# Three attentions rewritten: a Newton step for the reciprocal, the mask or bias added on VectorE, the row sums on TensorE, and the turns of q and k inside the loop

## The edit

In all three attentions:

- The mask (DA, MLA) or the bias (GQA) is no longer added by a matmul. VectorE adds it while it takes the maximum, in one instruction per query tile, and writes the negated scores to SBUF.
- The reciprocal on VectorE is replaced: ScalarE makes exp(2d) as a guess beside tanh(d), GpSimd adds 1, and VectorE makes two instructions of a Newton step. The square moves behind the turn and takes the place of ScalarE's copy out of PSUM.
- The row sums are no longer a by-product of ScalarE's square. TensorE multiplies each block of turned weights a second time, with a column of ones.
- q and k are turned inside the loop, a step or two ahead of use. Scores, turns of q and k, and turns of weights share three PSUM banks.
- DA turns and multiplies all 16 matrices instead of 8 combined ones and combines after the product, head by head inside the loop; its norm's squares are taken there too, and its gain is applied with the next turn.
- GQA's keys and values are reversed by a matmul with the anti-diagonal, where before the bias was; its bias comes by four DMAs instead of two.

The diff's core, with removed lines left out (the functions before stand above):

```diff
             def attention(a, groups):
                 nm = a.name
...
+                aq, ak, am, aw, ap, av = (S(f"{nm}_{x}") for x in
+                                          ("qT_made", "kT_made", "max_made", "w_made", "pT_made", "values_made"))
                 pe.wait_ge(S(f"{nm}_rows_ready"), 1)
...
+                for s, v in bank_free[4]:
+                    pe.wait_ge(s, v)
+                count = [0]
+                def bank():
+                    count[0] += 1
+                    return 5 + count[0] % 3
+                def pair(j):
                     free = [(aq, j + 1)] + ([(ak, j + 1)] if j < a.nkt else [])
...
+                    b = aux((nm, "qk", j), free, bank())
                     for t in range(TT):
                         i = pe.transpose(PS[0:a.rows, b, t * P:(t + 1) * P], a.qsrc(t, j), ident)
...
+                        o = PS[0:a.rows, b, T + t * P:T + (t + 1) * P]
+                        if j < a.nkt and a is gqa:
+                            i = pe.matmul(o, a.ksrc(t, j), anti, start=True, stop=True)
+                        elif j < a.nkt:
+                            i = pe.transpose(o, a.ksrc(t, j), ident)
                     i.then_inc(aux_full, 1)
...
                 def scores(s):
                     qt, kt, r0, r1 = a.place(s)
...
+                    b = aux((nm, "s", s), [(am, 2 * s + 2)], bank())
                     pe.wait_ge(aq, qt + 1)
                     pe.wait_ge(ak, kt + 1)
                     for t, c, n in a.segs:
...
+                        i = pe.matmul(PS[:, b, c:c + n], a.qT[r0:r1, qt, t * P:(t + 1) * P], a.kT[r0:r1, kt, 0:n],
+                                      start=True, stop=True)
                     i.then_inc(aux_full, 1)
...
+                def turn_weights(s):
+                    pe.wait_ge(aw, s + 1)
+                    b = aux((nm, "p", s), [(ap, s + 1)], bank())
                     for n, (_, _, c) in enumerate(a.blocks):
                         i = pe.transpose(PS[:, b, n * P:(n + 1) * P], a.S[:, s, c:c + P], ident)
                     i.then_inc(aux_full, 1)
...
+                def values(s):
+                    pe.wait_ge(ap, s + 1)
+                    h = s // 2 if a is da else s
+                    if a is da and s % 2 == 0 and h >= 2:
+                        pe.wait_ge(S("da_o_read"), 2 * (h - 1))
+                    for t in range(TT):
+                        ks = [(n, kt) for n, (qt, kt, _) in enumerate(a.blocks) if qt == t]
+                        if a is da:
+                            c = (2 * t + s % 2) * a.e
+                            o = PS[:, h % 3, c:c + a.e]
+                        else:
+                            c = h * a.e
+                            o = PS[:, 2 * t + c // 512, c % 512:c % 512 + a.e]
+                        for n, kt in ks:
+                            w = a.PT[:, s % a.ring, n * P:(n + 1) * P]
+                            pe.matmul(o, w, a.v(kt, h), start=(kt == 0), stop=(n == ks[-1][0]))
+                            i = pe.matmul(PS[:, den_bank(a, h), 2 * s + t:2 * s + t + 1], w, ones, start=(kt == 0), stop=(n == ks[-1][0]))
+                    i.then_inc(av, 1)
+                if a is gqa:
+                    b = aux((nm, "v"), [(S("v_turned"), 1)], bank())
+                    for t in range(TT):
+                        i = pe.matmul(PS[:, b, t * T:(t + 1) * T], anti,
+                                      gqkv[:, t, (GQA_H + GQA_KV) * GQA_DH:(GQA_H + 2 * GQA_KV) * GQA_DH], start=True, stop=True)
+                    i.then_inc(aux_full, 1)
+                for s in range(a.nsub + 5):
+                    for j in new_pairs(a, s) if s < a.nsub else ():
+                        pair(j)
                     if s < a.nsub:
                         scores(s)
...
+                    if 0 <= s - 3 < a.nsub:
+                        turn_weights(s - 3)
+                    if s == 5:
+                        for g in groups:
+                            acc_ready(g)
+                        if a is gqa:
+                            pe.wait_ge(S("v_turned"), 1)
+                    if s >= 5:
+                        values(s - 5)
+                ao = S(f"{nm}_o_read")
+                acc_free[groups[-1]] = acc_free[groups[-1] - 1] = [(ao, 2 * DA_H if a is da else 2)]
+                bank_free[4] = [(ao, 2 * DA_H if a is da else 2)]
...
             def attention(a):
                 nm = a.name
...
                 w_all = P * len(a.blocks)
...
+                def soft(s):
+                    act.wait_ge(S(f"{nm}_twice_made"), s + 1)
+                    if s >= 4:
+                        act.wait_ge(S(f"{nm}_w_made"), s - 3)
+                    for t, c, w in a.segs:
+                        cp.activation(a.hb[:, s % 4, c:c + w], a.S[:, s, c:c + w], ACT.Exp, scale=-2.0,
+                                      bias=twice[:, s, t:t + 1]).then_inc(S(f"{nm}_guess_made"), 1)
+                    act.wait_ge(S(f"{nm}_guess_made"), 2 * s + 2)
+                    for t, c, w in a.segs:
+                        cp.activation(a.S[:, s, c:c + w], a.S[:, s, c:c + w], ACT.Tanh, scale=-1.0,
+                                      bias=nmax[:, s, t:t + 1]).then_inc(S(f"{nm}_tanh_made"), 1)
+                def probs(s):
+                    act.wait_ge(aux_full, aux_at[(nm, "p", s)])
+                    if s >= a.ring:
+                        act.wait_ge(S(f"{nm}_values_made"), s - a.ring + 1)
+                    cp.activation(a.PT[:, s % a.ring, 0:w_all], PS[:, aux_bank[(nm, "p", s)], 0:w_all], ACT.Square,
+                                  scale=0.5, bias=minus1).then_inc(S(f"{nm}_pT_made"), 1)
+                if a is gqa:
+                    act.wait_ge(aux_full, aux_at[(nm, "v")])
+                    cp.copy(vback.rearrange("p t d -> p (t d)"), PS[:, aux_bank[(nm, "v")], :]).then_inc(S("v_turned"), 1)
+                for s in range(a.nsub + (8 if a is da else 4)):
+                    for j in new_pairs(a, s) if s < a.nsub else ():
+                        act.wait_ge(aux_full, aux_at[(nm, "qk", j)])
+                        if j < a.nkt:
+                            act.wait_ge(S(f"{nm}_kT_made"), j + 1)
+                        cp.activation(a.qT[0:a.rows, j, :], PS[0:a.rows, aux_bank[(nm, "qk", j)], 0:T], ACT.Copy,
+                                      scale=a.scale / 4).then_inc(S(f"{nm}_qT_made"), 1)
                     if s < a.nsub:
...
+                        soft(s)
+                    if 0 <= s - 3 < a.nsub:
+                        probs(s - 3)
+                    if a is da and s % 2 == 0 and 0 <= s - 8 < a.nsub:
+                        h = (s - 8) // 2
+                        act.wait_ge(S("da_o_read"), 2 * h + 2)
+                        for t in range(TT):
+                            cp.activation(da.sq[:, t, h * a.e:(h + 1) * a.e], da.O[:, t, h * a.e:(h + 1) * a.e], ACT.Square,
+                                          accum_out=sst[:, t * DA_H + h:t * DA_H + h + 1]).then_inc(S("da_sq_made"), 1)
+                    if a is gqa and s == a.nsub:
                         act.wait_ge(S("sink_diff"), 1)
                         cp.activation(sink_e, sink_e, ACT.Tanh).then_inc(S("sink_tanh"), 1)
+                    if a is gqa and s == a.nsub + 1:
                         act.wait_ge(S("sink_recip"), 1)
                         cp.activation(sink_e, sink_e, ACT.Square, scale=2.0, bias=minus1).then_inc(S("sink_exp"), 1)
...
                 splits_to(plan[f"{nm}_wo"][0] + AHEAD)
                 if a is da:
...
             def attention(a):
                 nm = a.name
...
                 cols = a.segs[-1][1] + a.segs[-1][2]
...
+                if a is gqa:
+                    dve.wait_ge(S("bias_in"), 64)
+                def largest(s):
+                    dve.wait_ge(aux_full, aux_at[(nm, "s", s)])
+                    b = aux_bank[(nm, "s", s)]
+                    for t, c, w in a.segs:
+                        extra = gbias[:, t, s, :] if a is gqa else mask[:, 2 * P - w:2 * P]
+                        V.tensor_tensor_reduce(a.S[:, s, c:c + w], PS[:, b, c:c + w], extra, -1.0,
+                                               neg_sinks[:, s:s + 1] if a is gqa else 3.0e38, ALU.add, ALU.min,
+                                               nmax[:, s, t:t + 1]).then_inc(S(f"{nm}_max_made"), 1)
+                def begin(s):
+                    dve.wait_ge(S(f"{nm}_tanh_made"), 2 * s + 2)
+                    dve.wait_ge(S(f"{nm}_comp_made"), s + 1)
+                    e = a.S[:, s, 0:cols]
+                    V.scalar_tensor_tensor(e, e, -1.0, a.hb[:, s % 4, 0:cols], ALU.add, ALU.mult).then_inc(S(f"{nm}_newton"), 1)
+                def finish(s):
+                    dve.wait_ge(S(f"{nm}_newton"), s + 1)
+                    e = a.S[:, s, 0:cols]
+                    V.scalar_tensor_tensor(e, e, 4.0, a.hb[:, s % 4, 0:cols], ALU.add, ALU.mult).then_inc(S(f"{nm}_w_made"), 1)
+                def head_out(h):
```

(160 more changed lines are left out.)

88 lines of the change are left out of this document (10 added, 78 removed).

## The program it belongs to

```python
# differential attention: 8 heads of 2 halves, so 16 score matrices; head width 64, values 128 wide
sc = einsum('bqhcd,bkhcd->bhcqk', qb, k) * 64 ** -0.5
p = masked_softmax(sc, chunk_mask(blk, s))          # key chunk (64) <= query chunk
a = p[:, :, 0] - lam * p[:, :, 1]
o = einsum('bhqk,bkhe->bqhe', a, v)
o = rms_norm(o, subln_g) * (1.0 - lambda_init)

# MLA: 16 heads, scores over 64 + 32 = 96, values 64 wide
sc = (einsum('bqhd,bkhd->bhqk', qn, k_nope) + einsum('bqhr,bkr->bhqk', qp, k_pe)) * 96 ** -0.5
o = einsum('bhqk,bkhe->bqhe', masked_softmax(sc, chunk_mask(blk, s)), v)

# GQA: 16 heads over 4 key heads of width 64, a bias by relative position, a sink per head
logits = where(valid, q @ k / 8 + bias, NEG_INF)
probs = softmax(concatenate([logits, sink], -1))[..., :-1]
out = einsum('bnhqk,bnkhd->bnqhd', probs, v)
```

## The kernel as it stood

| | |
|---|---|
| time, median of 3 runs | 2912.98 us (2912.12 to 2914.3) |
| time of the profiled execution | 2912.63 us |
| its span | 2910.6 us |
| mean granted TensorE clock | 0.939 |
| PE, busy | 2681.5 us (92%), 16067 matmuls |
| PEld, busy | 2380.3 us (82%) |
| DVE, busy | 1862.4 us (64%) |
| ACT, busy | 1288.8 us (44%) |
| POOL, busy | 718.0 us (25%) |
| chain that ended last | PE 77%, DVE 16%, ACT 3% |

### Profiler output for the unedited kernel

One profiled execution on the slowest core, in us unless ns is written; L12 is line 12 of the kernel. 1 busy time (PEld: TensorE's weight loads), 2 busy tenths in 40 slices (PEclk: granted clock), 3 DMA queues, 4 the chain that ended last, 5 costly groups with the idle time before them and its releaser, 6 DMA issues.

```text
span 2910.6 us, 47132 instructions
## 1 busy us (share of the span) xinstructions
PE 2681.5 (92%) x16067; PEld 2380.3 (82%) x16067; DVE 1862.4 (64%) x3152; ACT 1288.8 (44%) x1907; POOL 718.0 (25%) x738
## 2 busy tenths in 40 slices
PE   7769997899798988999999998998988999999998
PEld 6559975789697977899999997667977899999997
DVE  5777845778555999555555555555999555555554
ACT  4346543556444146444444444334246444444443
POOL 0000000000000110255555554000110255555554
PEclk9769998899999999999999999858999999999999
DMA  6125552146545312666666666205322666666664
GB/s 198 31 80 154 171 161 69 58 141 185 180 153 159 124 58 68 191 186 185 186 184 185 186 187 204 78 0 158 124 60 64 191 187 185 184 186 187 187 186 132
DMA packets 167706, 421.45 MB, mean 145 GB/s; under 512 B 13648, under 2 KB 64397, under 8 KB 167358
## 3 DMA queue, kind: packets, MB, share of 16 engines
q1 hardware_dynamic: 162894, 412.82, 47.2%
q10 hardware_dynamic: 4720, 7.37, 0.8%
HBM read 419.06 MB, written 1.08 MB: 144 GB/s over the span
## 4 chain that ended last, share of the span: by engine, by line
PE 77%; DVE 16%; ACT 3%; issue 2%; DVEq 1%; SPq 0%; ACTq 0%; DMA 0%; POOL 0%
PE PS L422 23%; PE PS L424 23%; PE PS L423 23%; DVE oh L1740 3%; DVE arena L1350 2%; PE PS L554 1%; DVE oh L1737 1%; PE PS L522 1%; DVE lo L1237 1%; PE PS L557 1%; PE PS L568 1%; DVE arena L1703 1%; ACT arena L882 1%; DVE arena L1707 1%; DVE arena L1637 1%
## 5 line engine op out<-in xcount | busy, mean ns | idle before, releaser
L1237 DVE TENSOR_TENSOR lo<-raw,hi 128x1024 fp32r<-128x1024 f32 x732 | 1008.2, 1381 | 808.0 <-ACT hi L851 806.0
L851 ACT ACTIVATE hi<-raw 128x1024 fp32r<-128x1024 f32 x732 | 766.4, 1053 | 515.9 <-PE PS L424 509.6
L422 PE MATMUL PS<-xh,hi 128*128 128x256 f32 x2784 | 789.1, 283 | 0.0
L423 PE MATMUL PS<-xl,hi 128*128 128x256 f32 x2784 | 788.9, 283 | 0.0
L424 PE MATMUL PS<-xh,lo 128*128 128x256 f32 x2784 | 788.7, 283 | 0.0
L422 PEld LDWEIGHTS PS<-xh,hi 128*128 128x128 f32 x2784 | 535.1, 192 | 8.8
L423 PEld LDWEIGHTS PS<-xl,hi 128*128 128x128 f32 x2784 | 535.0, 192 | 8.0
L424 PEld LDWEIGHTS PS<-xh,lo 128*128 128x128 f32 x2784 | 534.8, 192 | 0.0
L422 PE MATMUL PS<-hi,Ah 128*128 128x512 f32 x1024 | 404.9, 395 | 8.2 <-DVE lo L1237 7.1
L424 PE MATMUL PS<-hi,Al 128*128 128x512 f32 x1024 | 405.3, 396 | 0.0
L423 PE MATMUL PS<-lo,Ah 128*128 128x512 f32 x1024 | 404.8, 395 | 0.0
(11 more groups left out here) (211 smaller groups left out, 3134.4 us busy)
## 6 DMA issues: line engine op xcount, KB each, us to landing
raw<-in_peer_u SPq DMA_DIRECT2D x256, 512.0 KB, 3.6
raw<-in_peer_v SPq DMA_DIRECT2D x256, 512.0 KB, 4.3
raw<-in_ffn_w_up SPq DMA_DIRECT2D x88, 512.0 KB, 3.6
raw<-in_ffn_w_down SPq DMA_DIRECT2D x44, 512.0 KB, 4.3
raw<-in_peer_w_q SPq DMA_DIRECT2D x32, 512.0 KB, 4.6
raw<-in_da_w_qkv SPq DMA_DIRECT2D x24, 512.0 KB, 4.4
raw<-in_conv_w_in SPq DMA_DIRECT2D x24, 512.0 KB, 3.7
raw<-in_attn_w_qkv SPq DMA_DIRECT2D x12, 512.0 KB, 3.7
```

The source lines that it names most:

```text
L422: pe.matmul(o, ah, bh, start=start, stop=False)
L423: pe.matmul(o, ah, bl, start=False, stop=False)
L851: cp.activation(hi[:, s, 0:size], raw[:, s, 0:size], ACT.Copy).then_inc(hi_made, 1)
L1237: V.tensor_tensor(lo[:, s, 0:size], raw[:, s, 0:size], hi[:, s, 0:size].bitcast(F32), ALU.subtract).then_inc(lo_made, 1)
```

## A guess before measuring

VectorE's reciprocal was taken to bound DA and MLA, TensorE to bound GQA, with the change loading TensorE. DA +8, MLA +15 and GQA -10 us summed to +13 us: predicted 2924 us, range 2860 to 2962.

## Measured

New time over old: 1.0062, so slower.

The changed kernel takes 2919.78 us (median of 20 runs, 2917.79 to 2921.07), the kernel before 2910.78 us in the same runs (20, 2886.47 to 2914.3): a ratio of 1.0062, 95% interval 1.0042 to 1.0082, so slower by 9 us, or 0.6%. Of the runs of the kernel before, 11 lie near 2912 us (its trace ahead is one of these), 8 near 2888 us and one at 2893.06 us; those of the changed kernel lie on one level. The median of the kernel before is the lower edge of its upper level, so the 9 us hang on how many runs fell on each: against the upper level the changed kernel is 8 us slower, against the lower one 32.

What follows compares the result with a forecast made beforehand.

Steps and rivals of the forecast that it cites:

- sum of +13 us: Whole kernel: DA +8, MLA +15 and GQA -10 us, summed to +13 us; slower given 0.52.
- The reciprocal leaves VectorE, and TensorE becomes the bound: DA and MLA: VectorE, the bound before, is left about 3 us a step, while the change loads TensorE.
- DA +8 us: DA's loop: 5.4 us a step against 3.85, partly given back by turns ahead and the tail: +8 us.
- 33 records in 10 us: DA's loop: TensorE's record rate at the half clock, named in estimating 5.4 us a step.
- GQA -10 us: GQA's loop: 4 bias records lost, 8 sums and the turns gained; 7.0 to about 6.5 us a step.
- MLA +15 us: MLA's loop: 17 to 23 records; about even if the clock holds, +28 us at half, fall likelier: +15 us.
- The prediction's other branch, the full clock: MLA's loop: if the clock holds, 3.0 to 3.5 us a step less turns, so about even.
- 12 us of turns: MLA's loop: the time of its turns, subtracted from the cost of the longer steps.
- The other side: All three loops: full clock, steps 3.3 us in DA and MLA, 4 in GQA, near 2850 us; faster overall 0.40.
- the turns and the tail: DA: turns ahead of the loop (about 10 us) and the tail (about 7 us) give part back.

## Looking back

### Why the prediction was right in its sum by luck and wrong in most of its terms

The prediction was slower, 2924 us in 2860 to 2962, from a sum of +13 us, all of it in the three attention loops; measured were +9 us and 2919.78 us. The main cause of the measured outcome lies in no loop. It is the issue of GQA's bias: cut into four transfers of 512-byte runs, it held ScalarE 12.90 us ahead of a norm on the critical path, against 2.79 us for two transfers of 1 KB runs, and made the stretch ahead of GQA 10.2 us longer; with two transfers put back the kernel took 2909.05 us. The loops themselves, where TensorE's new work stands against VectorE's lost work, came out 2.0 us shorter than in the trace near 2912 us: DA +6.1, MLA -4.3, GQA -3.8 us.

- *The reciprocal leaves VectorE, and TensorE becomes the bound.* Right in DA: VectorE's busy share of the loop fell from 9.17 to 5.01 us of 10, TensorE's stands at 10.00, and the chain of waits is TensorE alone from 109 to 180 us. In MLA the chain runs through all four engines: from 516 to 545 us GpSimd's two instructions hold 16.1% of it, and the first Newton instruction on VectorE 10.3%.
- *DA +8 us.* Right: +6.1 us, at granted clock 0.50 as assumed. The step was forecast at 5.4 us and is 5.24. Yet 5.4 does not follow from the 33 records in 10 us that the forecast names: 15 of those and 6 sums of 0.24 us make 6.0.
- *GQA -10 us, from a step of 6.5 instead of 7.0 us.* Right in the step, too large in the total. The step took 6.51 us where it took 7.05, and the sums cost 0.22 us a record (27.8 us over 128 records when they were left out, at the same clock) against 0.23 assumed. What the forecast left out is the end of the loop. The last scores started 83.4 us after the rows were ready, against 91.1 before: 7.7 us gained. From there to the end of the last product it took 25.6 us, against 20.9: 4.7 given back, as a step's products with their sums take 3.4 us there, where they took 1.6 without. The stage gained 3.8 us.
- *MLA +15 us, since the clock would more likely than not fall to half.* Wrong. The granted clock was 0.96 to 1.00 from 510 to 540 us and 0.82 over the whole stage (0.83 before), and MLA took 94.8 us instead of 99.1. The prediction's other branch, the full clock, was the one that came. It was called about even; its own terms (3.0 to 3.5 us a step against 3.2, less 12 us of turns) make it -7 to -15 us.
- *The stretch ahead of GQA.* Missed. That the bias comes by four transfers was known, but the sum did not ask which engine issues them and what that engine does next. It cost 10.2 us, more than any loop.
- *The sum.* +8 +15 -10 was forecast, which makes 2926 us on top of 2912.98; the forecast stood at 2924, with no reason given for the difference. Measured were +6.1 -4.3 -3.8, and +10.2 where nothing was forecast. That the kernel came out slower, and near the sum, was luck: a term of +15 that did not come and one of +10 that was not seen stood in for each other.
- *The other side: TensorE, no longer stalled, is granted the full clock in all three loops, near 2850 us.* It did not come by itself. TensorE without a pause was not enough: 10.00 us busy of 10 at 0.50, for 70 us in GQA. It came when the column of ones behind the sums was widened: 64 columns gave DA the full clock (122.4 to 96.1 us), 256 gave it to GQA (138.4 to 113.4 us, in the one trace taken), and the kernel took 2872.66 us, with the slow bias issue still in it. The steps named for this branch (3.3 us in DA and MLA, 4 in GQA, less the turns and the tail) make about 2829 us and not 2850.
- *The measure of before.* The forecast was set against one level, 2912.98 us. The kernel before has a second, near 2888 us, at which its GQA loop gets the full clock from 1890 us on and takes 114.7 instead of 141.6 us. The changed kernel showed one level in 20 runs; in its trace GQA stands at 0.50 from 1880 us to the end of the loop. Against the lower level it is 32 us slower, and there GQA's clock weighs more than the bias issue: 137.8 against 114.7 us.

One point that the prediction took for granted is borne out by the trace: the exp that the Newton step needs brought no loads of tables. The line with exp has 3 loads of 1283 ns in the whole kernel, as the line with tanh had before. The Trainium skill (ScalarE: Activation LUTs, "Table sets: the hidden batching unit") says that exp and tanh lie in one set; the trace agrees.

What stays open: why MLA has the full clock in the middle of its loop and DA, with a similar step, does not, and what brings GQA's loop of the kernel before to the full clock in one run and not in another. Nor is MLA's clock the same in each run: with 64 columns in its sums, its stage took 89.3 us in one trace and 94.6 in another. No run varied MLA's shapes.

### What to carry to other kernels

Count what a change gives to TensorE in records and weight loads, not in columns: each record of a one-column matmul by 128x128 weights cost 0.22 us at the half clock here, and such a matmul has two; without the sums the kernel took 57.8 us less, part of it by a higher clock in DA. Count the end of a loop apart from its steps. When a transfer changes its run length, look up who issues it and what that engine owes next; here that cost 10.2 us, while the rewriting of three loops gained 2.0. Where a loop stands at the half clock with TensorE full, try what it does with more columns per weight load before cutting work, and read a kernel's levels in several traces before judging a change of 0.6%.

### What the runs showed of the hardware

- More work made the kernel faster: ones widened from 1 to 64 columns took the granted clock of DA's loop from 0.50 to 1.00 and its stage from 122.4 to 96.1 us; 256 columns did the same for GQA, 138.4 to 113.4 us.
- A busy TensorE in the profile is no sign of the full clock: 100% busy at 0.50 from 1890 to 1960 us in the changed kernel, and 100% busy at 1.00 with wide sums.
- One unchanged program on one core ran at two levels, 2888 and 2912 us, by the clock that one loop of some 100 us was granted.
- Issuing four transfers with 8256 packets in all held ScalarE 12.90 us, two with 4128 packets 2.71 to 2.85 us: the packets doubled and the hold grew more than fourfold. That is 2064 packets a transfer in both cases; the first two were issued in 2.53 us, the third and fourth held ScalarE 5.66 and 4.63 us. The trace does not show what the issue waited for.
- GpSimd's addition over 128x384 took 0.51 us before and 1.17 us after (128x512: 0.62 and 1.49 us), with another constant form but the same size. No run tells whether the form or the other work beside it did that. In MLA's loop it stood on the chain of waits (7.9% of it from 516 to 545 us).
